# Reordering the two-tile and three-tile expert turns of a mixture-of-experts kernel

### Which function is being tuned?

```python
def moe_swiglu(x, w_router, w_gu, w_down):
    xt = x.reshape(b * s, d)
    logits = (xt @ w_router).astype(jnp.float32)
    top_vals, top_idx = lax.top_k(logits, TOP_K)          # TOP_K = 2
    gates = jax.nn.softmax(top_vals, axis=-1)
    combine = jnp.sum(jax.nn.one_hot(top_idx, N_EXPERTS) * gates[..., None], axis=1)
    for e in range(N_EXPERTS):                            # 8
        gu = xt @ w_gu[e]                                 # 1024 x 5632
        g, u = gu[..., :D_FF_EXPERT], gu[..., D_FF_EXPERT:]
        y = y + combine[:, e:e + 1] * ((jax.nn.silu(g) * u) @ w_down[e])   # 2816 x 1024
    return y
```

### What does the change do?

The two constants that give the tiles of each turn and the rank of its expert are permuted together, so that the turns of two tiles are now the second, fifth and seventh. The first turn keeps its expert, three tiles and rank 0; the last now has three tiles and rank 4. Each rank keeps its number of tiles. Nothing else in the program is edited.

```diff
-TILES = (3, 3, 2, 3, 3, 2, 3, 2)
-TURN_RANK = (0, 1, 5, 2, 3, 6, 4, 7)
+TILES = (3, 2, 3, 3, 2, 3, 2, 3)
+TURN_RANK = (0, 5, 1, 2, 6, 3, 7, 4)
```

### What did one profiled run look like?

The page is one execution under the profiler, slowest core; times in us unless marked ns, Lnnn a source line. Parts: engine busy times, 40 slices in busy tenths (PEclk is TensorE's granted clock), DMA queues, the critical chain, the costliest instruction groups (busy, mean ns, idle before and its releaser), DMA issues.

```text
span 1158.5 us, 21225 instructions
## 1 busy us (share of the span) xinstructions
PE 1109.2 (96%) x9509; PEld 606.6 (52%) x9510; DVE 301.7 (26%) x529; ACT 224.0 (19%) x350; POOL 9.4 (1%) x53
## 2 busy tenths in 40 slices
PE   7887999999999899999999999999999999999968
PEld 5556999998578545344334343343344343353426
DVE  4664544453322615001100110100201100100143
ACT  2352444443222612000000000000100000000033
POOL 3000000000000000000000000000000000000000
PEclk9978999999999999999999999999999999999989
DMA  9805556554142308999999999999999999999971
GB/s 329 300 1 182 185 181 191 197 177 162 36 182 74 145 1 353 404 382 323 380 370 357 414 418 420 418 418 420 417 419 353 417 419 419 417 419 419 417 292 38
DMA packets 114025, 343.63 MB, mean 297 GB/s; under 512 B 7757, under 2 KB 30858, under 8 KB 113930
## 3 DMA queue, kind: packets, MB, share of 16 engines
q1 hardware_dynamic: 113930, 342.22, 76.2%
HBM read 341.15 MB, written 1.05 MB: 295 GB/s over the span
## 4 chain that ended last, share of the span: by engine, by line
PE 91%; DVE 4%; DMA 2%; SPq 1%; ACT 1%; issue 1%; DVEq 0%; ACTq 0%
PE ps L1867 35%; PE ps L1918 12%; PE ps L1595 6%; PE ps L1596 6%; PE ps L1597 6%; PE ps L1579 6%; PE ps L1923 4%; PE ps L1715 3%; DMA wring<-in_w_exp_down 2%; PE ps L1891 1%; SPq L380 1%; PE ps L1936 1%; PE ps L1846 1%; PE ps L1470 1%; PE ps L1492 1%; PE ps L1471 1%
## 5 line engine op out<-in xcount | busy, mean ns | idle before, releaser
L1867 PE MATMUL ps<-wring,xg 128*32 128x512 f32 (+1 forms) x4704 | 418.3, 503 | 1.5 <-DVE e_h L1311 1.5
L1867 PEld LDWEIGHTS ps<-wring,xg 128*32 128x32 f32 x4704 | 156.3, 110 | 242.8 <-issue 198.7
L1918 PE MATMUL ps<-wring,ehT 128*32 128x512 f32 x1408 | 169.7, 602 | 7.1 <-DMA wring<-in_w_exp_down 6.5
L1595 PE MATMUL ps<-dn_high,w_high 128*128 128x256 f32 x352 | 100.7, 286 | 2.5 <-DVE dn_low L1115 2.5
L1918 PEld LDWEIGHTS ps<-wring,ehT 128*32 128x32 f32 x1408 | 45.8, 111 | 105.4 <-issue 94.1
L1596 PE MATMUL ps<-dn_low,w_high 128*128 128x256 f32 x352 | 100.5, 286 | 0.0
L1597 PE MATMUL ps<-dn_high,w_low 128*128 128x256 f32 x352 | 100.5, 285 | 0.0
L1106 DVE TENSOR_TENSOR w_low<-ring,w_high 128x2048 fp32r<-128x2048 f32 x33 | 75.5, 2292 | 58.4 <-ACT w_high L694 58.4
L811 ACT COPY ehT<-ps 128x384 f32<-128x384 f32 (+1 forms) x24 | 10.5, 438 | 373.2 <-PE ps L1891 266.9
L1323 DVE COPY ehT<-ps 128x384 f32<-128x384 f32 (+3 forms) x24 | 10.8, 450 | 269.5 <-PE ps L1891 198.1
L1595 PEld LDWEIGHTS ps<-dn_high,w_high 128*128 128x128 f32 x352 | 68.5, 195 | 3.3 <-DVE dn_low L1115 2.9
(11 more groups left out here) (296 smaller groups left out, 972.2 us busy)
## 6 DMA issues: line engine op xcount, KB each, us to landing
wring<-in_w_exp_gu SPq DMA_DIRECT2D x128, 1024.0 KB, 16.0
wring<-in_w_exp_down SPq DMA_DIRECT2D x88, 1024.0 KB, 14.5
wring<-in_w_exp_gu SPq DMA_DIRECT2D x64, 768.0 KB, 14.2
ring<-in_w_ffn_gu SPq DMA_DIRECT2D x44, 512.0 KB, 4.9
ring<-in_w_ffn_down SPq DMA_DIRECT2D x11, 1024.0 KB, 4.9
ring<-in_w_ple_gate SPq DMA_DIRECT2D x4, 1024.0 KB, 4.9
ring<-in_w_q_b SPq DMA_DIRECT2D x4, 1024.0 KB, 5.0
ring<-in_w_o_b SPq DMA_DIRECT2D x4, 1024.0 KB, 6.3
```

The costliest lines, as they stand in the source:

```text
L1595: pe.matmul(out, high_l, high_r, start=first, stop=False)
L1867: return pe.matmul(ps[32 * quarter:32 * quarter + 32, bank, c0:c0 + 2 * nf * P], xg[:, member(n), k, 32 * b:32 * b + 32], w[:, :, f * P:(f ...
L1918: ins = pe.matmul(ps[32 * q:32 * q + 32, 3, :], turned(g, 2 * u + r, b, nb), w[:, r, half * 512:(half + 1) * 512], start=(g == 0 and u == ...
```

### How fast was the old version?

| what | value |
|---|---|
| median of three runs | 1161.89 us |
| the profiled execution's own time | 1160.59 us |
| its span in the trace | 1158.5 us |
| TensorE busy | 1109.2 us (96%) |
| VectorE busy | 301.7 us (26%) |
| ScalarE busy | 224.0 us (19%) |
| DMA queue of the weights | 342.22 MB, 76.2% of 16 engines |
| share of TensorE in the chain that ended last | 91% |

### Faster or slower?

The edit saved 0.73% of the run time.

| | before | after |
|---|---|---|
| median | 1162.16 us (4 runs, 1158.97 to 1163.2) | 1153.38 us (4 runs, 1151.58 to 1154.25) |
| the profiled execution's own time, its span | 1160.59 us, 1158.5 us | 1154.04 us, 1151.9 us |

The ratio is 0.9927, with a 95% interval of 0.9904 to 0.995; the medians lie 8.8 us apart. The prediction had 1155.4 us and a range of 1151 to 1161.

The account below looks back on a forecast made before the run. Weight loads and TensorE, needing almost the same time, were taken to bound the experts' stretch. About 8 us gained at the last down group less 1.5 us of tail gave about 6.5 us off 1161.89: 1155.4 us, 80% range 1151 to 1161.

Parts of the forecast that it names:

- the loads lose time while the ring is full: Experts' stretch: loads stop when the ring is full, moving 352 and 371 GB/s in the opening turn instead of 419.
- TensorE would gain about 9 us at the last down group: Last turn: without the 6.07 us wait and the slow group's extra 2.72 us, TensorE ends about 9 us earlier.
- the load time lost in the opening is never recovered: Opening turn of the old order: about 13 us of load time lost, still missing when TensorE waits at the end.
- the later pause: Where two three-tile turns meet in third and fourth place: part of the saving returns, but that loss existed before too.
- The 8 us of the opening: Opening, now followed by a two-tile turn: some 8 us of its load-time loss go; loads end 8 to 12 us earlier.
- two terms: Opening load loss: about 13 us in the old order, about 5 us where a two-tile turn follows.
- the later decides: At the last down group the later of loads' end and TensorE's end counts: about 8 us gained.
- The tail: Ahead of the closing scatter: a second part of results to split, 0.70 us each; with longer scatter 1.5 us back.
- both terms: The sum's two parts: about 8 us gained at the last down group, 1.5 us taken back behind it.
- The case named for the other side: Third and fourth turns, three tiles each, fill the ring, lose the same 13 us: 1163 us; slower had chance 0.07.

### Why was the prediction right, and where a step missed?

The main cause (a turn of two tiles is called short here, one of three tiles long): the experts' weights are loaded ahead of TensorE into a ring in on-chip memory, and in the old order TensorE ran out of loaded weights in the last turn. It waited 6.07 us for a unit of down weights, the 64 matmuls behind the wait took 9.77 us instead of 7.05, and another wait of 0.48 us came ahead of the last unit, which landed at 1123.4 us. The new order leaves a wait of 0.87 us and no slow group. When the old order was kept and 3 MB of the last turn's loads were left out, the time fell from 1162.19 to 1154.96 us by that alone; when the turns of two tiles came second, fifth and eighth, no wait for a load was left in the last turn and the kernel took 1151.13 us. The shortage went because the loads lost less time while the ring was full: they were some 12 us further on, and this took both a short turn in second place and one in fifth.

- That the loads lose time while the ring is full, and that TensorE is short of them at the end because of it, was right. The loads moved 367 GB/s from 500 to 650 us before and 394 after, at a full rate of 419.
- That TensorE would gain about 9 us at the last down group by losing the wait and the slow group behind it was about right: it took 17.8 us less up to the last turn's first down group and 8.4 us more from there to the end of the last one, 9.4 net; the wait and the slow group that are gone are 7.9 of it (6.07 + 2.72 - 0.87).
- The step that missed was that the load time lost in the opening is never recovered, so that the gain comes from there, with the later pause unchanged because it existed before too. In the old order the ring was full again from 860 to 915 us: the loads moved 384 GB/s, and their queue waited 38.4 of these 55 us for TensorE to be done with weights that lay in the ring. So by then the loads were as far ahead as the ring allows. Exchanging the second and third turns alone, which moves a short turn to second place, gave 1161.03 us against 1162.19: the opening was as fast as in the changed kernel (394 GB/s), but the long turns in the middle filled the ring again and lost the same 9.7 us there. The pause near 890 us had to shrink as well, and it did: in the changed kernel the loads ran at 414 GB/s from 650 to 800 us and at 418 from 800 to 950, against 418 and 406 before. Exchanging the fifth and sixth turns alone gave 1159.36 us against 1162.07. The two exchanges give 1.2 and 2.7 us alone and 11.1 together.
- That the number came near was in part luck: the reasoning put nothing on the exchange of the fifth and sixth turns, and without it the opening gave 1.2 us and not 6.5. The 8 us of the opening also came from two terms that were both too small, as the loss ran on into the second turn: 13 us lost before and 5 us left were forecast; from 500 to 650 us it was 18.6 us before ((1 - 367/419) x 150) and 8.9 us after ((1 - 394/419) x 150), which is 9.7 us of difference.
- That of the end of the loads and the end of TensorE's work the later decides, with the loads gaining less than TensorE (8 against 9 us), was close: after the change TensorE decides, but for the 0.87 us.
- The tail was mis-sized: 1.5 us were taken back for the second part of results in the last turn; from the last down group to the first update of `h` it cost 0.9 us (3.3 against 2.4). The order with short turns in second, fifth and eighth place has neither this nor the wait of 0.87 us: in the traces, counted from the first down group of the first turn, it took 650.4 us and the changed kernel 651.6. The 2.3 us between their medians (1151.13 and 1153.38) come from two separate comparisons whose intervals overlap.
- The size came out at 8.8 us instead of 6.5, because both terms erred the same way: the loads gained about 12 us, more than the 8 that bounded the sum, so that TensorE's 9 us bounded it, and the tail took less.
- The case named for the other side, that long turns in third and fourth place fill the ring again and lose all that the opening saved, did not come in the changed kernel: 1.4 us were lost there. It did come where a third long turn followed in fifth place: the exchange of the second and third turns alone lost 9.7 us there.
- The long last turn is no cause. Exchanging the seventh and eighth turns of the old order alone made the kernel slower, 1167.13 us against 1162.19.

### What carries over to other kernels?

Where a load stream of fixed size and a compute stream of uneven size run at nearly equal pace through a ring, order the turns so that the stock of loaded data is not full early and empty late: spread the short turns among the long ones. Three long turns in a row in the middle, with short ones behind, gave back all that the opening had saved, and two short ones in a row ahead of the last turn cost 4.9 us; two long ones side by side did no harm in the fastest order. Load time lost to a full ring costs nothing where it happens; it is paid where the stock runs out, here some 190 us behind the last pause (from 915 to 1102 us). Judge an order by all its pauses up to the last one, not by one of them: repairing a single pause can be undone by the next.

### What did the runs show of the hardware?

- A wait of TensorE for a load cost more than the wait. The granted clock was 0.50, its lower level (1.2 GHz), from 1108.5 to 1114 us in the kernel before, right behind 6.07 us without work, and 0.57 from 1108 to 1114 us behind a wait of 6.08 us where only the second and third turns were exchanged. With only the fifth and sixth exchanged the wait was 3.73 us; the clock behind it was 0.76 from 1106.2 to 1113.3 us, and 48 matmuls took 7.05 us instead of 5.36. The figures between 0.50 and 1.00 are means of stretches that hold both levels. Behind the 0.87 us in the changed kernel it stayed at 1.00.

```profile
1102.50:1108.50 6.00, 0.00 (x0) 0.00 (x0) 4.94 (x6) 4.70 (x6) 0.00 (x0) 0.89 1.02 420
1108.50:1114.00 5.50, 5.44 (x28) 1.38 (x32) 0.55 (x1) 0.00 (x0) 0.00 (x0) 0.50 1.02 419
1114.00:1119.30 5.30, 4.81 (x43) 1.28 (x36) 0.29 (x1) 0.45 (x2) 0.00 (x0) 1.00 1.00 409
```

  This is the kernel before, busy time in three stretches around that wait. The Trainium skill, "TensorE: Matmul & The Clock Gate", section "HAM oscillation — how this bites in real kernels", says that a wait for a DMA between groups of matmuls can throttle the array, so that the next group starts at the lower rate. By that rule the trace agrees: 64 matmuls took 9.77 us behind the wait and 7.05 us otherwise.
- The loads held 418 GB/s over 218 us before (900 to 1118 us) and over 306 us after (800 to 1106 us). The Trainium skill, "DMA: Bandwidth & Descriptors", section "Where 436 GB/s comes from", gives a ceiling of 435 GB/s for the fabric and says that for transfers from HBM the HBM side, about 358 GB/s, binds. Here the loads of the one core from HBM ran well above that, so the measurement decides.
